# Gate rows as float32 products in four column groups, summed by a 0/1 product, with the sum of squares behind them

### Which function is being tuned?

```python
def rms_norm(x, g):
    xf = x.astype(jnp.float32)
    y = xf * lax.rsqrt(jnp.mean(xf * xf, axis=-1, keepdims=True) + EPS)
    return (y * g.astype(jnp.float32)).astype(x.dtype)
...
def trunk_layer(x, conv_buf, C0, n0, m0, win_k, win_v, mem_k, mem_v, rel_bias, p):
    h = rms_norm(x, p['norm_mix'])
    proj = h @ p['w_in']
    sizes = [2 * M_QK, M_V, M_V, M_HEADS, M_HEADS, A_Q, A_KV, A_KV]
    idx = np.cumsum(sizes)[:-1].tolist()
    qk_m, v_m, o_m, ig, fg, q_a, k_a, v_a = jnp.split(proj, idx, axis=-1)
...
        (ig + p['b_igate']).astype(f32), (fg + p['b_fgate']).astype(f32),
...
    k_a = rms_norm(k_a.reshape(B, L, A_KV_HEADS, A_HD), p['k_norm_a'])
...
def mlstm_chunkwise(q, k, v, ig, fg, C0, n0, m0):
    lf = jax.nn.log_sigmoid(fg)
```

### What was edited?

The 16 gate products now take the raw x as float32 (not the high and low parts of x times the gain) and gate weights that VectorE has multiplied by the gain. Block `4 r + j` goes into column group j (32 output rows), so four groups each sum up four blocks. VectorE copies the four partial sums to SBUF, and a product with a 0/1 matrix adds the groups and puts the two gates into rows 0 to 3 and 32 to 35. The gate products come ahead of the product of the sums of squares. The square of the keys on ScalarE moves from behind chunk 15 to behind chunk 14, ahead of the gates' logarithms.

```diff
+    for j in range(4):
+        for r in range(2 * MH):
+            c[32 * j + r, C_GATE + 32 * (r // MH) + r % MH] = 1
...
-        for c, what in ((12, "norm_x"), (12, "gates_mm"), (13, "gates_a"), (14, "gates_ln"), (15, "gates_b"),
+        for c, what in ((12, "gates_mm"), (12, "norm_x"), (13, "gates_sum"), (13, "gates_a"), (14, "k_square"), (14, "gates_ln"), (15, "gates_b"),
...
             def gates_mm():
 
-                pe.wait_ge(sem["dve_once"], before["wg_split"] + 3)
-                for kt in range(KT):
-                    half, k = divmod(kt, 8)
-                    w = wgx[:, half, MH * k:MH * k + P]
-                    for i, a in enumerate((act_hi, act_lo)):
-                        m = mm(M[1][:, 0:NT], w, a[0][:, kt, :], kt == 0 and i == 0, kt == KT - 1 and i == 1)
+                pe.wait_ge(sem["dve_once"], before["wg_ready"] + 2)
+                for r in range(4):
+                    for j in range(4):
+                        kt = 4 * r + j
+                        m = mm(M[1][32 * j:32 * j + 32, 0:NT], wgx[:, 2 * MH * kt:2 * MH * kt + 32], xT[:, kt, :],
+                               r == 0, r == 3)
                 m.then_inc(sem["pe_once"], 1)
+
+            def gates_sum():
+                pe.wait_ge(sem["dve_once"], before["g_parts"] + 1)
+                mm(M[1][0:64, 0:NT], cst[:, C_GATE:C_GATE + 64], nsq[:, :]).then_inc(sem["pe_once"], 1)
...
-            def k_norm():
+            def k_square():
                 act.wait_ge(sem["tile_out"], 2 * KVA + 1)
                 A(qsq[:, 0, :], khat, ACT.Square).then_inc(sem["k_sq"], 1)
                 act.wait_ge(sem["k_sq"], 1)
+
+            def k_norm():
                 act.wait_ge(sem["k_ss"], 1)
...
             def gate_weights():
                 dve.wait_ge(sem["wg_in"], 16)
...
+                n = 2 * MH * KT
+                tt(wgx[:, 0:n].rearrange("p (k g) -> p k g", k=KT), wg_raw[:, 0:n].rearrange("p (k g) -> p k g", k=KT),
+                   gcol[:, 0:KT].unsqueeze(2).to_broadcast([P, KT, 2 * MH]), MUL).then_inc(sem["dve_once"], 1)
...
             def gates_a():
                 ig, z, nz, e, ln, lf, b, g, gs, seg, res = (grow[:, r, :] for r in range(11))
                 dve.wait_ge(sem["pe_once"], before["gates_pre"] + 1)
+                copy(nsq[:, :], M[1][:, 0:NT]).then_inc(sem["dve_once"], 1)
+                dve.wait_ge(sem["dve_once"], now("g_parts"))
+                dve.wait_ge(sem["pe_once"], before["gates_sum"] + 1)
                 tt(ig, M[1][0:MH, 0:NT], rstd[0:MH, :], MUL).then_inc(sem["dve_step"], 1)
                 dve.wait_ge(sem["dve_step"], now())
-                tt(res, M[1][64:64 + MH, 0:NT], rstd[64:64 + MH, :], MUL).then_inc(sem["dve_step"], 1)
-                dve.wait_ge(sem["dve_step"], now())
-                tt(ig, ig, res, ADD).then_inc(sem["dve_step"], 1)
-                dve.wait_ge(sem["dve_step"], now())
                 ts(ig, ig, pr(R_BG, 1, MH), ADD).then_inc(sem["dve_step"], 1)
                 dve.wait_ge(sem["dve_step"], now())
                 tt(z, M[1][32:32 + MH, 0:NT], rstd[32:32 + MH, :], MUL).then_inc(sem["dve_step"], 1)
                 dve.wait_ge(sem["dve_step"], now())
-                tt(res, M[1][96:96 + MH, 0:NT], rstd[96:96 + MH, :], MUL).then_inc(sem["dve_step"], 1)
-                dve.wait_ge(sem["dve_step"], now())
-                tt(z, z, res, ADD).then_inc(sem["dve_step"], 1)
-                dve.wait_ge(sem["dve_step"], now())
                 ts(z, z, pr(R_BG + 1, 1, MH), ADD).then_inc(sem["dve_step"], 1)
```

More of the change, by code:

```diff
@@ L74 @@
 C_HEAD = C_SEL + ND
-C_END = C_HEAD + 34
+C_GATE = C_HEAD + 34
+C_END = C_GATE + 64
 R_SINKB, R_SINKD, R_BG, R_M0C, R_N0 = 115, 131, 133, 135, 143
@@ L186, in gate_columns @@
 def gate_columns(w_in):
-    out = np.zeros((P, 2, 96), np.float32)
-    g = w_in[0][:, COL_G:COL_G + 2 * MH].reshape(2, 8, P, 2, MH)
-    out[:, :, 0:64] = g.transpose(2, 0, 3, 1, 4).reshape(P, 2, 64)
+    out = np.zeros((P, 2 * MH * KT + 24), np.float32)
+    g = w_in[0][:, COL_G:COL_G + 2 * MH].reshape(KT, P, 2 * MH)
+    out[:, 0:2 * MH * KT] = g.transpose(1, 0, 2).reshape(P, 2 * MH * KT)
     return out
@@ L209 @@
 ONCE = dict(
-    pe_once=dict(xss_bc=1, gates_pre=1, kv_T=1, kv_rev=1, gcols_T=1, dsc_mm=1, dprob_T=1, dout_mm=1, dout_T=1, km_T=1, xd_mm=1,
+    pe_once=dict(gates_pre=1, xss_bc=1, gates_sum=1, kv_T=1, kv_rev=1, gcols_T=1, dsc_mm=1, dprob_T=1, dout_mm=1, dout_T=1, km_T=1, xd_mm=1,
                  xdp_T=1, xdv_mm=2, xdo_T=1),
@@ L213 @@
                   da_hi=4, km_out=2, xd_exp=1, xdp_out=2, od_act=1),
-    dve_once=dict(eps_ready=1, wg_split=3, diag_ready=3, rstd_x=1, g_nz=1, g_exps=1, kdup_out=2, vtok_out=2, vrev_out=1,
+    dve_once=dict(eps_ready=1, wg_ready=2, diag_ready=3, rstd_x=1, g_parts=1, g_nz=1, g_exps=1, kdup_out=2, vtok_out=2, vrev_out=1,
                   gcols_out=4, rm_ready=1, memk_ready=8, qd_ready=4, d_max=1, qr_ready=3, dprob=1, dpn_out=1, da_lo=4, vm_ones=2, kd_ready=1, n_state=1, xd_max=1,
@@ L272, in layer_kernel @@
         act_lo = [sb("a_lo", [P, KT, NT], F32R), sb("b_lo", [P, KT, NT], F32R)]
-        wg_raw = sb("wg_raw", [P, 2, 96])
-        wgx = sb("wgx", [P, 2, 160], F32R)
+        wg_raw = sb("wg_raw", [P, 2 * MH * KT + 24])
+        wgx = sb("wgx", [P, 2 * MH * KT + 24])
         cst = sb("cst", [P, C_END])
@@ L400, in _ @@
                 if b == 1:
-                    load(wg_raw[:, :, :], ins["gates"], sem["wg_in"])
+                    load(wg_raw[:, :], ins["gates"], sem["wg_in"])
             for c in range(2 * RING, 4 * RING):
@@ L796, in m_num @@
                 m.then_inc(sem["m_num"], 1)
-            do = dict(norm_x=norm_x, gates_mm=gates_mm, columns=columns, k_norm=k_norm, q_sums=q_sums, q_turn=q_turn,
+            do = dict(norm_x=norm_x, gates_mm=gates_mm, gates_sum=gates_sum, columns=columns, k_norm=k_norm, q_sums=q_sums, q_turn=q_turn,
                       keys_turn=keys_turn, keys_rev=keys_rev, dec_scores=dec_scores,
@@ L1274, in conv_gate @@
                 act.wait_ge(sem["conv_sig"], now("conv_sig"))
-            do = dict(mem_prep=mem_prep, mem_squares=mem_squares, x_prep=x_prep, mem_norm=mem_norm, norm_x=norm_x, gates_ln=gates_ln, gates_exp=gates_exp, k_norm=k_norm, q_squares=q_squares, q_root=q_root,
+            do = dict(mem_prep=mem_prep, mem_squares=mem_squares, x_prep=x_prep, mem_norm=mem_norm, norm_x=norm_x, gates_ln=gates_ln, gates_exp=gates_exp, k_square=k_square, k_norm=k_norm, q_squares=q_squares, q_root=q_root,
                       x_squares=x_squares, dec_turn=dec_turn,
@@ L1520, in gate_weights @@
                 dve.wait_ge(sem["wg_in"], 16)
[L1521 to L1526, removed]
+                n = 2 * MH * KT
+                tt(wgx[:, 0:n].rearrange("p (k g) -> p k g", k=KT), wg_raw[:, 0:n].rearrange("p (k g) -> p k g", k=KT),
+                   gcol[:, 0:KT].unsqueeze(2).to_broadcast([P, KT, 2 * MH]), MUL).then_inc(sem["dve_once"], 1)
+                dve.wait_ge(sem["dve_once"], now("wg_ready"))
+                copy(wgx[:, n:n + 24], wg_raw[:, n:n + 24]).then_inc(sem["dve_once"], 1)
+                dve.wait_ge(sem["dve_once"], now("wg_ready"))
             for c in range(RING - 1):
```

### What does the profiler show before the change?

The page is one execution under the profiler, slowest core; times in us unless marked ns, Lnnn a source line. Parts: engine busy times, 40 slices in busy tenths (PEclk is TensorE's granted clock), DMA queues, the critical chain, the costliest instruction groups (busy, mean ns, idle before and its releaser), DMA issues.

```text
span 1337.5 us, 27598 instructions
## 1 busy us (share of the span) xinstructions
PE 1320.2 (99%) x10144; PEld 1296.8 (97%) x10144; DVE 853.1 (64%) x1316; ACT 633.3 (47%) x922; POOL 110.8 (8%) x155
## 2 busy tenths in 40 slices
PE   7999999999999999999999999999999999999999
PEld 7999989989999989999999999999999999999999
DVE  7767888775765477566564656655656655556664
ACT  7675666677444466444332434333434333344332
POOL 0022001110523103000001000001000001000000
PEclk9999999999999999999999999999999999999999
DMA  9985445645746956745447654547754556744544
GB/s 380 322 234 187 139 142 186 211 158 199 302 157 194 293 206 235 268 147 180 160 167 283 228 169 159 171 169 252 253 173 157 173 168 233 285 162 157 173 165 156
DMA packets 77692, 272.72 MB, mean 204 GB/s; under 512 B 8604, under 2 KB 17644, under 8 KB 75952
## 3 DMA queue, kind: packets, MB, share of 16 engines
q1 hardware_dynamic: 59184, 215.49, 47.0%
q0 software_dynamic: 18304, 56.31, 12.8%
q10 hardware_dynamic: 144, 0.09, 0.0%
HBM read 259.11 MB, written 13.77 MB: 204 GB/s over the span
## 4 chain that ended last, share of the span: by engine, by line
PE 88%; DVE 5%; DMA 2%; ACT 2%; issue 2%; SPq 0%; ACTq 0%; DVEq 0%
PE g L545 84%; PE m L545 3%; DMA raw<-in_stream 2%; DVE arena L1485 1%; DVE wlo L1499 1%; DVE arena L1482 1%; ACT arena L1008 1%; ACT whi L1026 1%; DMA arena<-in_memT 0%; DVE rstd L1488 0%; DVE small L1760 0%; PE m L770 0%; DVE small L1482 0%; DVE arena L1478 0%; ACT b_hi L1008 0%
## 5 line engine op out<-in xcount | busy, mean ns | idle before, releaser
L1499 DVE TENSOR_TENSOR wlo<-raw,whi 128x1024 fp32r<-128x1024 f32 x388 | 474.4, 1232 | 317.4 <-ACT whi L1026 301.4
L1026 ACT ACTIVATE whi<-raw 128x1024 fp32r<-128x1024 f32 x388 | 407.9, 1059 | 467.5 <-PE g L545 406.2
L545 PE MATMUL g<-a_hi,whi 128*128 128x288 f32 x1632 | 354.2, 298 | 1.7 <-DVE wlo L1499 1.3
L545 PE MATMUL g<-a_lo,whi 128*128 128x288 f32 x1632 | 349.4, 295 | 0.0
L545 PE MATMUL g<-a_hi,wlo 128*128 128x288 f32 x1632 | 348.4, 295 | 0.0
L545 PE MATMUL g<-b_hi,whi 128*128 128x288 f32 x1344 | 289.3, 297 | 0.0
L545 PE MATMUL g<-b_lo,whi 128*128 128x288 f32 x1344 | 288.0, 295 | 0.0
L545 PE MATMUL g<-b_hi,wlo 128*128 128x288 f32 x1344 | 286.5, 294 | 0.0
L545 PEld LDWEIGHTS g<-a_hi,whi 128*128 128x128 f32 x1632 | 260.8, 188 | 6.5 <-issue 4.1
L545 PEld LDWEIGHTS g<-a_hi,wlo 128*128 128x128 f32 x1632 | 261.6, 187 | 0.0
L545 PEld LDWEIGHTS g<-a_lo,whi 128*128 128x128 f32 x1632 | 261.5, 188 | 0.0
(11 more groups left out here) (187 smaller groups left out, 763.0 us busy)
## 6 DMA issues: line engine op xcount, KB each, us to landing
raw<-in_stream SPq DMA_DIRECT2D x388, 512.0 KB, 3.6
arena<-v_scratch POOLq DMA_DIRECT2D x8, 2048.0 KB, 16.3
arena<-in_state_C POOLq DMA_DIRECT2D x16, 512.0 KB, 11.7
arena<-in_kdT POOLq DMA_DIRECT2D x8, 512.0 KB, 9.8
arena<-in_cache_mem_v POOLq DMA_DIRECT2D x8, 512.0 KB, 9.7
out_s_C<-arena POOLq DMA_DIRECT2D x8, 512.0 KB, 4.2
arena<-in_xT SPq DMA_DIRECT2D x4, 576.0 KB, 8.3
arena<-in_memT SPq DMA_DIRECT2D x4, 512.0 KB, 7.2
```

Of the source, the lines that this page charges most:

```text
L545: return pe.matmul(out, lhsT, rhs, start=start, stop=stop, skip_group_check=True)
L1026: act.activation(whi[:, s], raw[:, s], ACT.Copy).then_inc(sem["hi_done"], 1)
L1499: dve.tensor_tensor(wlo[:, s], raw[:, s], f32(whi[:, s]), SUB).then_inc(sem["chunk_split"], 1)
```

### How fast was the old version?

| what | value |
|---|---|
| time, median of 3 runs | 1339.59 us (1338.81 to 1339.77) |
| the profiled execution's own time | 1339.24 us |
| its span | 1337.5 us |
| TensorE products, busy | 1320.2 us, 99% |
| TensorE weight loads, busy | 1296.8 us, 97% |
| VectorE, busy | 853.1 us, 64% |
| ScalarE, busy | 633.3 us, 47% |
| share of TensorE in the chain that ended last | 88% |

### What was expected?

TensorE, busy 99% of the span, was taken as the bound; some 3.5 us saved was taken back by a 3.7 us standstill, leaving the stream 0.3 us later: 1339.9 us, range 1338.2 to 1341.0.

### Did it help?

Change in run time: +0.14%.

| | kernel before | changed kernel |
|---|---|---|
| median (lowest to highest), 20 runs each | 1339.07 us (1338.54 to 1340.62) | 1340.49 us (1339.61 to 1343.33) |
| ratio to before, 95% interval | | 1.0014 (1.0008 to 1.0021) |
| the profiled execution's own time, span | 1339.24, 1337.5 us | 1340.45, 1338.7 us |
| TensorE products, busy | 1320.2 us | 1319.5 us |
| VectorE, busy | 853.1 us | 851.7 us |

The changed kernel is 1.4 us slower, clear of the noise. In its 20 runs the mean granted clock of TensorE was 0.999 to 1.0 in 13 (1339.6 to 1341.0 us) and 0.997 in seven (1341.8 to 1343.3 us).

The account below looks back on a forecast made before the run.

Parts of the forecast that it names:

- The price of the products: At the gates, 32 float32 instructions of 288 columns in overlapping column groups cost about 2.1 us, replacing about 4.4 us.
- The two waits that I expected to go: On TensorE, gates started first fill the 1.30 us wait for the diagonal; the 0.36 us key-norm wait for ScalarE goes.
- The rival in which groups do not overlap: Gates without overlapping column groups take some 7 us more, time 1347 us; a slower outcome had chance 0.05.
- The standstill: At the summing product TensorE, ready at 54.8 us, stands still 3.7 us until VectorE's copy is done at 58.5.
- the forecast of "no change": Whole kernel: time within 0.2% of the kernel before, chance 0.88.
- The delay of VectorE by 0.65 us: Sum of squares, behind the gates, runs from about 51.1 instead of 50.45 us; VectorE's reciprocal and all behind slip 0.65.
- I expect nothing later to amplify that: After the key norm, TensorE's stream is 0.3 us later, and nothing further on makes that larger.
- my sum was +0.3: TensorE's sum ends at 59.0 against 58.4 us before; less 0.36 at the key norm, the stream is 0.3 us later.
- The move of the square: At the key norm, TensorE's 0.36 us wait for ScalarE should go.

### Why was the prediction right in its range and 0.6 us short of the time?

**Main cause.** The change takes about 4.0 us of products and waits off TensorE, adds a summing product of 0.63 us, and gives the rest back at once. TensorE stands still 3.40 us at the new summing product, because VectorE copies its input only behind a reciprocal, two tiles and a split. Then the granted clock falls from 1.00 to 0.50, which makes the next chunk 1.64 us longer (4.82 instead of 3.18 us).

Behind that stands a second obstacle that is enough by itself. The square of the keys was moved ahead of the gates' exponential, together with ScalarE's wait for it. With that second wait ahead of the exponential, the load of its table (1.28 us) starts only when VectorE has delivered the gate rows, and so lies on the chain over ScalarE and VectorE. "Early" in this table means that ScalarE's wait for its own square was moved away from there, to the root of the key norm; the figures are ratios to the kernel before:

| | table load behind the gate rows | table load early |
|---|---|---|
| summing product behind chunk 13: standstill | 1.0014 (1.0008 to 1.0021), the change itself | 1.0015 (1.0006 to 1.0024) |
| summing product behind chunk 14: no standstill there | 1.0015 (1.0006 to 1.0024) | 0.9993 (0.9984 to 1.0002) |

Removing either one alone gains nothing. With both gone the kernel took 1337.69 us, and its interval lies below those of the other three corners; against 1338.53 us of the kernel before, on the same chip, the gain is not clear of the noise.

That the low clock comes of the standstill is shown by a run with 24 more products in it: the mean granted clock was 1.0 in all its executions, and from the gates to the key norm TensorE took 16.53 us instead of 18.08. That run still took 1341.32 us, so what the clock alone is worth in the total is read from the rows and not shown by a time.

**The price of the products: right.** I took 2.1 us for the 32 float32 instructions in four column groups, from another place of the trace where groups overlap. They took 2.14 us. The two waits that I expected to go, 1.30 us for the diagonal of the sums of squares and 0.36 us for ScalarE at the key norm, went. The rival in which groups do not overlap is out; I put it at some 7 us more, but four times 2.1 us would have been some 6 us more.

**The standstill: right.** I forecast that TensorE would reach the summing product some 3.7 us before VectorE's copy, since the copy stands behind reciprocal, two tiles and a split. It waited 3.40 us. That the standstill gives back what the products saved was the core of the forecast of "no change", and that holds.

**The delay of VectorE by 0.65 us: depends on the run.** I forecast that the product of the sums of squares, now behind the gates, starts 0.65 us later and delays VectorE's chain by as much. It now starts 2.1 us behind the end of chunk 12 and no longer when the diagonal is ready. In the profiled execution that was 50.38 us, as early as before (50.45), because the chunks had come 0.8 us sooner (the last pair of chunk 12 at 47.89 instead of 48.72 us); in other executions of changed kernels it was 50.84, 51.13 and 51.87 us.

**"I expect nothing later to amplify that": the step that failed.** I counted the standstill at its own length. It cost 1.64 us more, because of the low clock. Adding up TensorE's terms from the end of chunk 12: -1.30 (diagonal), -2.3 (gates), -0.36 (key norm), +3.40 (wait), +0.63 (summing product, 57.69 to 58.32), +1.64 (low clock), together +1.7 us; my sum was +0.3. By the rows it is 1.9 us from there to the turn of the keys, the first product that needs VectorE's scaled keys (47.89 to 73.17 against 48.72 to 72.06); the other 0.2 us is the first pair of chunk 13, which takes 0.48 us instead of 0.27. In the profiled executions 0.8 us of this is hidden by the earlier chunks, and the turn of the keys comes 1.11 us later than before (73.17 against 72.06).

That the forecast came so close is in part luck. It added its 0.3 us to a median of three runs, 1339.59 us; over 20 runs the kernel before took 1339.07 us, so the time went up by 1.4 us and not by 0.3.

**The move of the square: counted only as a gain.** I booked a gain of 0.36 us for it. Made alone in the kernel before, it put the medians at 1339.29 against 1338.53 us, which is not clear of the noise (ratio 1.0005, 0.9996 to 1.0014); but by the rows the table load then waits for the gate rows (61.54 instead of 59.77 us), and the exponential starts at 62.83 instead of 61.42. This is not needed to explain the 1.4 us, since TensorE does not wait at the turn of the keys in the changed kernel. But it is why taking away the standstill alone (1340.31 us) gained nothing: a wait of 2.83 us then stood at the turn of the keys.

**Still open.** A further 0.2 us or so appears near 180 us in every run with the new gates (in the changed kernel TensorE waits 0.98 instead of 0.74 us for VectorE's low part of the probabilities) and not in the run with the early square alone. Its cause was not traced.

### What carries over to other kernels?

When work is taken off the busiest engine, follow the result that it waits for next on the other engines' lists, in their order: here the copy stood behind a reciprocal, two tiles and a split, and the gain became a wait at the same place. Price a long standstill of TensorE together with the clock behind it, from the windows' granted clock, and not by its length alone. Before moving a small ScalarE instruction and its wait ahead of a function with another table, look whether the table load still comes ahead of the long wait; moving one wait behind it was worth 1.34 us of the chain here.

### What did the runs show of the hardware that was not expected?

**A wait decides when a table is loaded.** With one wait ahead of the exponential the load ran while ScalarE waited (59.77 us in the kernel before; 56.76 and 56.85 us in two kernels with the second wait moved away). With two, the load came behind the wait for VectorE (60.77 us in the changed kernel, 61.54 us in the kernel before with the early square).

**The same standstill costs differently from run to run.** Behind the wait of 3.40 us the low clock lasted until about 62 us in one execution and until 64 us in another, whose summing product was already slow; behind a wait of 2.83 us in a third the clock stayed at 1.00. The mean clocks of 0.997 to 1.0 over the runs of the changed kernel go with the spread of its times, 1339.6 to 1343.3 us.

**A wait can be room for the start.** TensorE runs at the slower pace at its start, for a time that differs: pairs of products come 0.43 us apart instead of 0.24 until 12.4 us in the kernel before, 10.6 in the changed one and 13.75 in the run with filling products. TensorE's timeline of the kernel before:

```profile
11.98 0.63 PE L545 MATMUL g<-whi,b_hi 128*128 128x256 f32 x2
12.40 0.51 PE L545 MATMUL g<-whi,b_lo 128*128 128x256 f32 x2
12.75 0.40 PE L545 MATMUL g<-wlo,b_hi 128*128 128x256 f32 x2
```

In that kernel the squares' product waited for the diagonal, and started at 50.45 us, and at 50.52 in the run with the early square alone, whose chunk 12 ended 0.7 us sooner; this wait took up the difference. The gate products that now fill it pass the difference on to VectorE's chain. In the profiled execution with filling products the gates started 1.55 us later than in that of the changed kernel (49.79 against 48.24 us), and its span was 1.5 us longer (1340.2 against 1338.7 us), so the later start covers the difference between these two. Whether it also shifts the medians was not tested.
